# Encoder with a mixture of experts: which weight units of the first expert pass sit in the ring and which in four borrowed buffers

## The edit

The four borrowed buffers hold the up units (4 to 7) of the first pass, and the gate units (0 to 3) go to ring slots 0 to 3. The places in the program at which the twelve early transfers are issued stay: where a gate unit was fetched, an up unit is, and the reverse. The next pass's four gate units (12 to 15), which go to ring slots 0 to 3, now wait for the releases of units 0 to 3 instead of 4 to 7. The memory vectors, which go to `front`, are issued behind unit 16 instead of behind unit 12. Both layers are changed, the memory vectors in the first alone.

```diff
                         if pairs is None:
                             at += 24 * ((it - 1) // 2)
-                        if pairs is None and at < EXTRA:
-                            pe.wait_ge(moe.extra_in[at], 16)
-                            return extra[at][:, :].rearrange("p (e k) -> p e k", e=2)
-                        at -= EXTRA
+                        if pairs is None and 4 <= at < 4 + EXTRA:
+                            pe.wait_ge(moe.extra_in[at - 4], 16)
+                            return extra[at - 4][:, :].rearrange("p (e k) -> p e k", e=2)
+                        if pairs is not None or at >= 4:
+                            at -= EXTRA
...
-                    if early and n < EXTRA:
-                        to, arrived = extra[n][:, :], moe.extra_in[n]
+                    if early and 4 <= n < 4 + EXTRA:
+                        to, arrived = extra[n - 4][:, :], moe.extra_in[n - 4]
+                    elif early and n < 4:
+                        to, arrived = ring[:, n, :], moe.expert_in[n]
                     else:
                         to, arrived = ring[:, (n - EXTRA) % ESLOT, :], moe.expert_in[(n - EXTRA) % ESLOT]
...
                         if n < ESLOT:
                             sp.wait_ge(moe.units_free, 2 * PER_PASS * passed_pair + RELEASE[24 + n - ESLOT])
+                        elif lo == FETCHED and n < FETCHED + 4:
+                            sp.wait_ge(moe.units_free, RELEASE[n - FETCHED])
                         else:
                             sp.wait_ge(moe.units_free, 2 * PER_PASS * passed_pair + (2 * PER_PASS * (lo == 0) + RELEASE[n - ESLOT]))
...
-                            if written_pair(pair) == 0 and n == 12:
+                            if written_pair(pair) == 0 and n == 16:
                                 sp.dma_start(front[:, 0:2048], a["mem"]).then_inc(moe.mem_in, 16)
...
-                        for at in (0, EXTRA + 4, EXTRA + 5, EXTRA + 6):
+                        for at in (4, EXTRA + 4, EXTRA + 5, EXTRA + 6):
                             early(at)
...
                 for n in range(2):
                     sp.wait_ge(*last_reader[U_MQ + n])
-                    early(EXTRA + n)
+                    early(n)
                 sp.wait_ge(*filled["mem_scores"])
                 early(EXTRA + 7)
                 sp.wait_ge(*filled["attT"])
-                early(1)
-                early(2)
+                early(5)
+                early(6)
                 for n in range(2):
                     sp.wait_ge(*last_reader[U_MO + n])
-                    early(EXTRA + 2 + n)
+                    early(2 + n)
                 sp.wait_ge(*filled["routed"])
-                early(3)
+                early(7)
```

## The program it belongs to

```python
for l in range(DEPTH):                    # DEPTH = 2
    ...                                   # mixer, residual add
    x = x + memory_cross_attention(rmsnorm(x, mem_q_norm_g[l]), rmsnorm(mem, mem_kv_norm_g[l]),
                                   mem_w_q[l], mem_w_k[l], mem_w_v[l], mem_w_o[l])
    x = x + hierarchical_moe(rmsnorm(x, ffn_norm_g[l]), ...)

def expert_block(args):                   # inside hierarchical_moe, one expert
    tok, wt, e = args
    xb = hf[tok]
    y = (jax.nn.silu(xb @ w_gate[e]) * (xb @ w_up[e])) @ w_down[e]
    return y * wt[:, None].astype(y.dtype)
```

## The kernel as it stood

| What | Value |
|---|---|
| time, median of three | 1550.42 us (1547.95 to 1552.05) |
| profiled execution, its time | 1552.91 us |
| profiled execution, its span in the trace | 1551.1 us |
| TensorE matmul busy | 1292.0 us, 83% of the span |
| VectorE busy | 340.0 us, 22% |
| ScalarE busy | 224.2 us, 14% |
| moved by DMA | 484.49 MB, mean 312 GB/s over the span |
| gate and up matmuls (L965) | 291.4 us busy, 199.2 us idle before them |
| largest single releaser of that idle time | up weights landing in the ring, 137.6 us |

### Its profile

One profiled execution on the slowest core, in us unless ns is written; L12 is line 12 of the kernel. 1 busy time (PEld: TensorE's weight loads), 2 busy tenths in 40 slices (PEclk: granted clock), 3 DMA queues, 4 the chain that ended last, 5 costly groups with the idle time before them and its releaser, 6 DMA issues.

```text
span 1551.1 us, 22543 instructions
## 1 busy us (share of the span) xinstructions
PE 1292.0 (83%) x9904; PEld 829.3 (53%) x9904; DVE 340.0 (22%) x800; ACT 224.2 (14%) x465; POOL 111.0 (7%) x83
## 2 busy tenths in 40 slices
PE   8999999999669696787689999999976757757767
PEld 7477888884326352343247668889632413314324
DVE  2264630121010110101113377410211101001012
ACT  2312211211000010000011042321111001100012
POOL 1400201000200000000002013400000000000000
PEclk9999999999789898899889999999999979979978
DMA  9633038547999999999998330295599999999995
GB/s 365 246 109 110 4 128 352 212 177 325 420 421 421 416 417 421 417 422 421 421 400 314 108 110 3 97 392 209 217 421 421 421 421 422 421 422 422 422 422 203
DMA packets 90054, 484.49 MB, mean 312 GB/s; under 512 B 4464, under 2 KB 4976, under 8 KB 40944
## 3 DMA queue, kind: packets, MB, share of 16 engines
q1 hardware_dynamic: 89968, 483.21, 76.9%
HBM read 482.15 MB, written 1.05 MB: 312 GB/s over the span
## 4 chain that ended last, share of the span: by engine, by line
PE 49%; issue 31%; DMA 16%; DVE 2%; SPq 1%; ACT 1%; PEldq 1%; PEld 0%; POOL 0%; POOLq 0%; DVEq 0%; ACTq 0%
PE bank L405 13%; DMA ring<-in_w_up 12%; PE bank L414 5%; PE bank L693 4%; DMA ring<-in_w_down 4%; PE bank L965 3%; PE bank L488 2%; PE bank L443 2%; PE bank L937 2%; PE bank L939 2%; PE bank L455 2%; PE bank L914 2%; PE bank L1004 2%; PE bank L834 1%; PE bank L511 1%
## 5 line engine op out<-in xcount | busy, mean ns | idle before, releaser
L965 PE MATMUL bank<-ring,const 128*32 128x512 f32 x1920 | 291.4, 765 | 199.2 <-DMA ring<-in_w_up 137.6
L965 PEld LDWEIGHTS bank<-ring,const 128*32 128x32 f32 x1920 | 78.4, 136 | 392.7 <-issue 392.7
L405 PE MATMUL bank<-front,ring 128*128 128x256 f32 x704 | 155.2, 380 | 0.0
L405 PEld LDWEIGHTS bank<-front,ring 128*128 128x128 f32 x704 | 133.4, 190 | 18.3 <-issue 1.0
L1458 DVE TENSOR_TENSOR small<-small,bank 128x512 f32<-128x512 f32 x16 | 11.0, 688 | 477.6 <-PE bank L965 477.6
L1463 DVE TENSOR_TENSOR xT<-xT,bank 128x512 f32<-128x512 f32 x64 | 44.0, 688 | 235.8 <-PE bank L1018 235.8
L414 PE MATMUL bank<-ring,front 128*128 128x512 f32 x192 | 83.8, 595 | 0.0
L996 PE MATMUL bank<-xT,const 128*128 128x256 f32 x320 | 73.4, 385 | 0.0
L914 PEld LDWEIGHTS bank<-const,xn 128*128 128x128 f32 x576 | 66.0, 192 | 10.9 <-issue 10.8
L996 PEld LDWEIGHTS bank<-xT,const 128*128 128x128 f32 x320 | 59.6, 190 | 20.7 <-issue 13.4
L1004 PE MATMUL bank<-ring,const 128*32 128x512 f32 x512 | 58.3, 595 | 12.5 <-ACT dsm L1745 12.5
(11 more groups left out here) (353 smaller groups left out, 1490.9 us busy)
## 6 DMA issues: line engine op xcount, KB each, us to landing
ring<-in_w_up SPq DMA_DIRECT2D x64, 2048.0 KB, 28.7
ring<-in_w_down SPq DMA_DIRECT2D x60, 2048.0 KB, 27.3
ring<-in_w_gate SPq DMA_DIRECT2D x56, 2048.0 KB, 29.2
ring<-in_w_in SPq DMA_DIRECT2D x10, 2048.0 KB, 15.6
ring<-in_w_out SPq DMA_DIRECT2D x4, 2048.0 KB, 7.8
ring<-in_mem_w_q SPq DMA_DIRECT2D x4, 2048.0 KB, 8.0
ring<-in_mem_w_o SPq DMA_DIRECT2D x4, 2048.0 KB, 23.5
ring<-in_w_down SPq DMA_DIRECT2D x8, 1024.0 KB, 22.5
```

The source lines that it names most:

```text
L405: mm = pe.matmul(b[:, q * T:(q + 1) * T], w[:, ch, (f + q) * P:(f + q + 1) * P], rhsT[:, ch, :], start=ch == 0, stop=ch == DC - 1)
L965: mm = pe.matmul(bank[3 + part][e * SLOTS:(e + 1) * SLOTS, :], xg[:, ch, e * SLOTS:(e + 1) * SLOTS], w[e // 2][:, e % 2, q * DE:(q + 1) * ...
```

## Expected

The prediction took the stream of expert weights to bound the kernel where the change acts. Two head starts of 7.7 us, 15.4 us less up to 1 us, took 1550.4 to 1535.4 us; predicted 1535 us, 8 in 10 between 1531 and 1541.

## On the chip

Change in run time: -1.0%.

| What | Before | After |
|---|---|---|
| time, median | 1551.24 us (4 runs, 1547.95 to 1552.59) | 1535.69 us (4 runs, 1535.09 to 1536.89) |
| ratio, 95% interval | | 0.9897 (0.9877 to 0.9916) |
| span of the profiled execution | 1551.1 us | 1535.1 us |
| TensorE idle before the gate and up matmuls | 199.2 us | 186.1 us |
| moved by DMA | 484.49 MB | 484.49 MB |

The change took 15.5 us off, 1.0%. Work and traffic are the same; TensorE waits less.

What follows compares the result with a forecast made beforehand.

Steps and rivals of the forecast that it cites:

- The expert stage is bound by the stream of weights: Both layers' expert stages: DMA busy throughout at 419 and 420 GB/s, TensorE only 308.5 of 402 and 271.8 of 391 us.
- The stream started late because the units read first lay in buffers that freed no ring slot: Second pass's first fetch: issued at 356.09 us, though TensorE finished two gate units, in borrowed buffers, by 348.40 us.
- The head start is 7.7 us a layer: Start of the second pass's stream: units 12 and 13 can go at 348.4 us, 7.7 us earlier in each layer.
- No gap where unit 16, the first up unit of the second pass, must follow: Behind units 12 to 15: their 20 us keep the queue running until about 368.4 us; unit 16's release stays at 368.13 us.
- Up to 1 us of the gain, over both layers, is lost on the way: From stream start to layer end: later landings move forward with the start; up to 1 us of 15.4 us lost.
- The sum, 15.4 us less up to 1 us: Whole kernel: 2 x 7.7 = 15.4 us, less up to 1 us, so 1550.4 - 15 = 1535.4 us.
- The rival, a clock that falls further and makes TensorE the bound: Both expert stages: clock falls below 0.88, 5% on TensorE's 580 us; about 1560 us, chance of slower 0.02.

## Review

### Why the prediction was right

It forecast 1535 us, and the changed kernel took 1535.7 us. The mechanism was right, but that the point was met so closely is in part luck: in the traces the earlier stream is worth some 13 us of the 15.5 us, and the forecast had put it at 15 us. The steps one by one:

**The expert stage is bound by the stream of weights: held.** Before, DMA moved 419 and 420 GB/s through the two expert stages while TensorE was busy for 308.5 of 402 us and 271.8 of 391 us. After, the rate is 420 and 422 GB/s.

**The stream started late because the units read first lay in buffers that freed no ring slot: held, and it is the main cause.** In the 7.7 us from the start of gate's second half to the first new fetch, DMA moved 0 GB/s in the first layer and 2 GB/s in the second. With the changed placement but the old, later release the kernel took 1550.3 us, ratio 1.000 (0.999 to 1.001) to before; with the earlier release 1535.7 us. With it in the first layer alone it took 1543.3 us, in the second alone 1543.6 us. The release carries the whole gain, about 7 us a layer; the placement is what allows it.

**The head start is 7.7 us a layer: 7.4 us.** The forecast counted from the first matmul of gate's second half; the release comes with the last matmul of the first half, 0.3 us later, and the fetch goes out 3.77 us behind gate's start instead of 11.15 us.

**No gap where unit 16, the first up unit of the second pass, must follow: held, narrowly.** The second pass's four gate units last 20 us, by their 8.4 MB and 419 GB/s. Unit 16 was issued at 368.84 us, 19.4 us behind the first of them, and DMA moved 401 GB/s in the two microseconds around the end of the four. By these times a start earlier by more than about 0.6 us would run into the release that unit 16 waits for; no run tried it.

**Up to 1 us of the gain, over both layers, is lost on the way: put too low, it was 2 us.** The distance from a layer's first gate matmul to the start of its last half of up was, in the profiles:

| | fetch late | fetch early | difference of the means |
|---|---|---|---|
| first layer | 438.40, 438.34, 438.75 us | 431.96, 432.61 us | 6.2 us |
| second layer | 412.72, 412.78, 412.58 us | 406.67, 405.59 us | 6.6 us |

(Late are the kernel before, the one with the old release, and the layer left alone in each one-layer kernel; early the changed kernel and the layer changed in each.) Of the 7.4 us of head start, 1.2 us in the first layer and 0.8 us in the second do not reach the last weights; why is open. The kernel with all four units behind the second release (that of the first chunk of up) has 436.93 and 410.28 us there: 1.6 and 2.4 us less than late, for a head start of 2.6 us a layer. So its 7.1 us by medians are 4.0 us in this table. The distance thus follows the start of the stream, less 0.2 to 1.2 us a layer.

Two such rows, TensorE's timeline of the kernel before and of the one after, last half of up in the second layer:

```profile
1510.60 6.31 PE L965 MATMUL bank<-ring,const 128*32 128x512 f32 x32 [3.78 <-DMA ring<-in_w_up]
```

```profile
1496.25 5.29 PE L966 MATMUL bank<-ring,const 128*32 128x512 f32 x32 [4.79 <-DMA ring<-in_w_up]
```

Both begin when the DMA lands: 412.72 us and 406.67 us behind gate's start. TensorE still waits 3.8 to 4.8 us for the last weights, so the stream sets the end in both.

**The sum, 15.4 us less up to 1 us: met with the help of a term that it lacked.** By the table the mechanism gives 6.2 + 6.6 = 12.8 us; in the two profiles before and after alone it is 6.4 + 6.1 = 12.5 us of the 16.0 us between their spans. Of the rest 2.6 us lie between the first layer's last half of up and the second layer's gate, and 1.7 us behind the second layer's last half of up begins; the changed kernel's first layer starts 0.7 us later. Most of these 2.6 and 1.7 us are TensorE's clock in single stretches. These windows show the end of the router ahead of the second layer's experts, before and after (us, busy of PE, PEld, DVE, ACT, POOL, granted clock, DMA share, GB/s):

```profile
1078.60:1082.00 3.40, 3.40 (x28) 3.25 (x27) 0.69 (x1) 0.63 (x1) 0.00 (x0) 1.00 0.29 65
1082.00:1090.00 8.00, 8.00 (x37) 7.54 (x37) 4.38 (x27) 2.75 (x4) 0.71 (x1) 0.57 1.00 386
```

```profile
1072.10:1075.50 3.40, 3.40 (x25) 3.17 (x24) 0.69 (x1) 0.63 (x1) 0.00 (x0) 1.00 0.15 29
1075.50:1083.30 7.80, 7.26 (x50) 6.50 (x50) 4.22 (x26) 2.42 (x4) 0.71 (x1) 1.00 0.98 403
```

The granted clock was 0.57 before and 1.00 after. From the router's last sums of squares (L874, at 1082.33 us before and 1076.47 us after) to gate's first matmul that stretch lasted 15.55 us and 13.11 us: 2.4 us of the difference between the two profiles. Behind them, 1.0 us is in the second layer's last half of up, 6.31 against 5.29 us at a granted clock of 0.58 and 0.68, and 0.7 us in the last sums of squares, 1.87 against 1.20 us at 0.50 and 0.80.

Is that fall of the clock chance, or does the change do away with it? Six profiles can be compared there, by the time from the last early transfer's issue to gate's first matmul in the second layer. The two kernels with the late fetch in both layers have 13.85 and 13.88 us; those with the early fetch in both layers, with it in the first alone, and with all four units behind the second release have 12.05, 12.04 and 12.04 us; the one with the early fetch in the second layer alone has 12.73 us. In that last kernel the clock also fell in the first layer's router, ahead of the first wait in which it differs from the changed kernel, which kept 1.00 there. So it does come and go by itself; whether a shifted second layer meets it less often stays open. Medians point the same way without settling it: 14.6 us lie between the kernel with the old release and the changed one, 1.8 us more than the table's 12.8 us, with an interval of some 3 us either way on the change. The forecast's 15 us were thus met by a mechanism worth about 13 us in the traces, and some 2 us that it had not foreseen and whose cause is not settled.

**The rival, a clock that falls further and makes TensorE the bound: did not happen.** The granted clock through the expert stages was 0.88 before and 0.87 to 0.89 after, and TensorE went on waiting for DMA.

### What to carry to other kernels

Where a stage is bound by one long stream of loads, look at when its first transfer that needs a free place can go, and put what is read first into the buffers that the stream takes next; buffers that are used once should hold what is read later. Count the head start in the queue's own issue times against the first matmul of the stage, and check that the next release comes before the added transfers run out: here with about half a microsecond to spare. A gain of a per cent in two profiles should be split by stretch before it is credited to the change, as 2.4 us of these 16.0 us lay in one stretch with another clock.

### What the runs showed of the hardware

TensorE's clock fell within work that kept it busy. In the kernel before it was granted 1.00 up to 1082 us and 0.57 in the 8 us behind, with TensorE busy for all 3.40 and all 8.00 us of the two windows; in the kernel with the earlier release in the second layer alone, the first layer's router shows such a fall too, in its windows (columns as above):

```profile
330.00:334.00 4.00, 4.00 (x33) 3.97 (x32) 0.69 (x1) 0.63 (x1) 0.00 (x0) 0.86 0.69 227
334.00:342.00 8.00, 8.00 (x34) 7.29 (x34) 4.46 (x27) 2.96 (x5) 0.71 (x1) 0.64 0.99 392
```

The matmuls ahead of the fall are narrow ones, 1 and 36 columns wide. The sixteen transposes at L853, behind them, took 3.65 us in both, and 1.95 us in the kernel after, where the clock stood; the ratio of 1.87 lies near that of the two levels, 1.2 and 2.4 GHz. The Trainium skill, "TensorE: Matmul & The Clock Gate", Part 1, says of the rise of the clock at the start of a kernel that it comes after more or fewer matmuls from run to run of the same kernel. Here it is a fall in the middle of the work, and it too came and went, with 0.57 and 1.00 for the same instructions in two kernels. What makes the clock fall in one execution and not in another was not tried.
